# Adding the causal mask tile by tile, next to each score matmul, in two attention-like stages of a two-block decoder

### What does this kernel compute?

```python
# differential attention: 8 heads, two components c, blocks of 128 queries
s = jnp.einsum('bhcqd,bhckd->bhcqk', q_blk, k).astype(jnp.float32)
s = jnp.where(kpos[None, :] <= qpos[:, None], s, -jnp.inf)
p = jax.nn.softmax(s, axis=-1)

# state-space branch: 32 heads, two chunks of 128 tokens
cs = jnp.cumsum(a, axis=-1)
diff = cs[..., :, None] - cs[..., None, :]
mask = jnp.tril(jnp.ones((t, t), dtype=bool))
decay = jnp.where(mask, jnp.exp(jnp.where(mask, diff, 0.0)), 0.0)
scores = cb[:, :, :, None] * decay
```

### Which lines change?

In `diff_scores`, the mask of a component is added right after that component's score matmul; before, both score matmuls came first and then both masks. In `quad`, the one mask matmul of 512 columns for four heads becomes four of 128 columns, each behind its head's matmul; every head's matmul now begins a new accumulation (`start=True`).

```diff
@@ diff_scores
                 for c in range(2):
                     rows = slice(64 * c, 64 * c + 64)
                     mm(s[:, c, 0:(t + 1) * P], d_q[rows, h, t * P:(t + 1) * P], d_k[rows, h, 0:(t + 1) * P],
                        start=True, stop=False)
-                for c in range(2):
                     last = mm(s[:, c, t * P:(t + 1) * P], ident_b[:], later_b[:], start=False, stop=True)
                 last.then_inc(da["s"], 1)
@@ quad
                     for i in range(4):
                         h = 8 * g + 4 * q + i
                         mm(ps[:, 5, i * P:(i + 1) * P], da_m[:, t * SSD_HEADS + h:t * SSD_HEADS + h + 1].to_broadcast([P, P]), upto_m,
-                           start=i == 0, stop=False)
-                    last = mm(ps[:, 5, :].rearrange("p (h l) -> p h l", h=4), later_b[:], ident_b[:].unsqueeze(1).to_broadcast([P, 4, P]),
-                              start=False, stop=True)
+                           start=True, stop=False)
+                        last = mm(ps[:, 5, i * P:(i + 1) * P], later_b[:], ident_b[:], start=False, stop=True)
                     last.then_inc(sa["c"], 1)
```

### Where does the old version spend its time?

How to read it: one execution, slowest core, us unless ns; L and a number is a source line. 1 busy time by engine, 2 the same in 40 slices (tenths; PEclk the granted TensorE clock), 3 DMA queues, 4 the chain that set the end, 5 groups by cost and what they waited for, 6 DMA issues and landing times. The chain is left out here.

```text
span 1756.3 us, 32288 instructions
## 1 busy us (share of the span) xinstructions
PE 1582.0 (90%) x12136; PEld 1369.0 (78%) x12136; DVE 1138.0 (65%) x1769; ACT 891.4 (51%) x1699; POOL 290.3 (17%) x333
## 2 busy tenths in 40 slices
PE   6996899997998999989877779898989989789999
PEld 4986788886885888879766667777867977678888
DVE  4574666765364676665999965657567555456675
ACT  3323644456255544446766665454465455354443
POOL 3000311121000311123755500002100003031101
PEclk9998999998796999988988889999989988999999
DMA  6221355443721455533332332223434324135552
GB/s 272 77 94 47 125 188 192 176 164 115 168 73 49 168 179 181 191 144 121 121 118 97 120 113 80 103 94 132 162 96 166 115 99 144 71 126 187 192 179 84
DMA packets 35313, 233.69 MB, mean 133 GB/s; under 512 B 3840, under 2 KB 6912, under 8 KB 7936
## 3 DMA queue, kind: packets, MB, share of 16 engines
q1 hardware_dynamic: 30816, 223.75, 35.6%
q10 hardware_dynamic: 3216, 4.19, 1.5%
q0 software_dynamic: 1168, 4.20, 0.8%
HBM read 227.93 MB, written 4.19 MB: 132 GB/s over the span
## 5 line engine op out<-in xcount | busy, mean ns | idle before, releaser
L362 PE MATMUL ps<-xa_hi,w_hi 128*128 128x256 f32 x1680 | 628.7, 379 | 85.4 <-issue 24.2
L1389 DVE TENSOR_TENSOR w_lo<-raw,w_hi 128x1024 bf16<-128x1024 f32 x420 | 538.7, 1283 | 192.4 <-ACT w_hi L866 190.1
L866 ACT CAST w_hi<-raw 128x1024 fp32r<-128x1024 f32 x420 | 437.8, 1044 | 357.8 <-PE ps L364 176.5
L364 PE MATMUL ps<-xa_bf,w_lo 128*128 128x256 bf16 x1680 | 493.1, 293 | 0.0
L363 PE MATMUL ps<-xa_lo,w_hi 128*128 128x256 f32 x1680 | 479.8, 286 | 0.0
L362 PEld LDWEIGHTS ps<-xa_hi,w_hi 128*128 128x128 f32 x1680 | 353.5, 210 | 96.7 <-issue 80.5
L363 PEld LDWEIGHTS ps<-xa_lo,w_hi 128*128 128x128 f32 x1680 | 340.4, 203 | 0.7
L362 PE MATMUL ps<-xb_hi,w_hi 128*128 128x256 f32 x704 | 262.5, 378 | 17.7 <-DVE xb_lo L1402 6.7
L390 PE MATMUL ps<-xb_hi,w_hi 128*128 128x256 f32 x768 | 274.0, 363 | 0.0
L364 PEld LDWEIGHTS ps<-xa_bf,w_lo 128*128 128x128 bf16 x1680 | 165.9, 99 | 72.7
L392 PE MATMUL ps<-xb_bf,w_lo 128*128 128x256 bf16 x768 | 217.0, 283 | 0.0
(11 more groups left out here) (270 smaller groups left out, 2345.1 us busy)
## 6 DMA issues: line engine op xcount, KB each, us to landing
raw<-weights SPq DMA_DIRECT2D x210, 1024.0 KB, 4.8
band<-arena ACTq DMA_DIRECT2D x1, 3072.0 KB, 34.0
arena<-band POOLq DMA_DIRECT2D x8, 256.0 KB, 3.3
arena<-gla_masks SPq DMA_DIRECT2D x1, 1088.0 KB, 15.2
H<-x_t SPq DMA_DIRECT2D x1, 1024.0 KB, 4.9
arena<-mem_t POOLq DMA_DIRECT2D x1, 1024.0 KB, 5.2
arena<-band POOLq DMA_DIRECT2D x8, 128.0 KB, 2.6
out_t<-H ACTq DMA_DIRECT2D x8, 128.0 KB, 2.0
```

The lines of the kernel that those rows point to most:

```text
L362: mm(ps[:, bank, 0:T], w_hi[:, s, k], X.hi[:, k], start=k == 0, stop=False)
L364: last = mm(ps[:, bank, 0:T], w_lo[:, s, k], X.bf[:, k], start=False, stop=k == KC - 1)
L866: nc.scalar.copy(w_hi[:, j % HI_SLOTS].rearrange("p k n -> p (k n)"), raw[:, j // 2 % RING, j % 2]).then_inc(hi_done, 1)
L1389: TT(w_lo[:, j % HI_SLOTS].rearrange("p k n -> p (k n)"), raw[:, j // 2 % RING, j % 2], w_hi[:, j % HI_SLOTS].rearrange("p k n -> p (k n)" ...
```

### How fast was the old version?

| | |
|---|---|
| time, median of 3 | 1758.07 us (1752.44 to 1758.19) |
| profiled execution, its own time | 1758.07 us |
| its span in the trace | 1756.3 us |
| PE (TensorE matmul) busy | 1582.0 us, 90% |
| PEld (TensorE weight load) busy | 1369.0 us, 78% |
| DVE (VectorE) busy | 1138.0 us, 65% |
| ACT (ScalarE) busy | 891.4 us, 51% |
| POOL (GpSimd) busy | 290.3 us, 17% |
| calls of `diff_scores` | within 468 to 551 us |
| calls of `quad` | within 1056 to 1202 us |

### What was expected?

The prediction took TensorE's stream to set the pace where the change acts. A quad gain of 1 to 1.8 us and an attention cost of 0 to +1 us summed to about -0.5 us: 1757.5 us, range 1750 to 1766.

### Faster or slower?

The edit cost 0.77% of the run time.

The kernel after the change takes 1770.24 us (median of 4 runs, 1767.61 to 1771.73), the kernel before 1755.73 us in 4 runs (1752.44 to 1758.19): ratio 1.0077, 95% interval [1.0057, 1.0096], so by the ratio about 13.5 us slower (the two medians lie 14.5 us apart). That lies above the forecast range, and the kernel is slower by more than 0.5%.

A forecast was written before the change was run, and what follows sets the result against it.

The forecast's parts named there:

- TensorE sets the pace there: Where the change acts, TensorE runs back to back and ScalarE waits 33.4 us for masks; added TensorE time counts nearly fully.
- the attention's four matmuls in another order: Differential attention, `diff_scores`: same four matmuls reordered, masks 0.06 us each, put at 0 to +1 us for 16 calls.
- a quad gains 1 to 1.8 us in all: State-space branch: a quad falls from 1.31 us to 1.20 or 1.25 us, saving 1.8 or 1 us over 16 quads.
- The price of a narrow mask: Quads: a 128-column bf16 mask behind two f32 records holds TensorE's stream only 0.04 us, its weight load hidden.
- The rival that was named: Quads: a narrow mask costs as much as an f32 record, 0.136 us, +5 us; slower by over 0.5%: chance 0.10.
- the strongest way to the other side: F32/bf16 switches expose weight loads: quads +5 us, attention +2 to +4 us, about 1766 us; slower by over 0.5%: 0.10.
- exposed weight loads in the attention: Differential attention: 16 to 32 switches between f32 and bf16 weights each expose a load, +2 to +4 us more.

### Why was the prediction wrong?

The main cause of the 13.5 us is the full-height mask between the two score matmuls of `diff_scores`. The change in that function alone made the kernel slower by 0.70% [0.53, 0.87] (about 12 us), and with masks of 64 rows in the same order, which leave out half of the mask's sum, 0.10% [0.01, 0.20] was left. Two things are lost in each of 16 calls:

- *The overlap of the two components.* Their score matmuls use array rows 0 to 63 and 64 to 127. Before, they ran side by side: four records in 0.43 us at 128 keys and 0.63 us at 256. With both components put on rows 0 to 63, and the two masks still behind both, they took 0.64 and 1.06 us, and that alone made the kernel slower by 0.48% [0.32, 0.65]. After the change the mask, which needs all rows, stands between them, and the second component starts only after it.
- *One more change between 64 and 128 rows.* A call after the change takes 0.30 us more than one that has only lost the overlap (1.06 against 0.76 us, 1.49 against 1.18 us). Of this, 0.20 us is a second wait before a mask: after the change two records of 128 columns hold a mask back for 0.42 us, twice in a call, 0.84 us, where four in a row on the same rows held it back for 0.64 us. The other 0.10 us is the second component's start 0.15 us after the first mask, less 0.05 us by which the last mask holds its successor back more briefly. With 64-row masks both losses are gone: a call takes 0.48 us at 128 keys and 0.69 us at 256.

Together: 0.55 + 0.21 + 0.30 = 1.06 us at 128 keys, and 0.76 + 0.42 + 0.31 = 1.49 us at 256. In half of the calls at 256 keys before, TensorE then waited for VectorE anyway (1.12 us to its next work), which hid a part. Over all calls TensorE's stretch from the first score matmul to its next other work went from 16.5 to 26.8 us; with the overlap alone taken away it was 21.0 us. The Trainium skill, "TensorEngine Tiling (Array Packing)", Tiling Modes, Key Properties, says that different tiles of the array can load weights and multiply in parallel, and that a change of the tiling mode drains TensorE. The trace agrees with the first (0.43 us side by side, 0.64 us on the same rows); the 0.30 us a call for one more change of height fits the second, but no run here tells a drain from another cost of that change.

Some 1.5 us more in the same stage lie outside the calls (11.8 against 10.3 us). In the 20 us from the first score matmul the granted clock fell from 0.66 to 0.60 on average, as the stretch at the lower level (1.2 GHz) lasted longer. It was 0.60 with the change in `diff_scores` alone and 0.59 with both components on the same rows, but 0.66 with 64-row masks and with the change in the quads alone, so it goes with the longer calls. A call at the lower level also loses more (at 128 keys 0.83 us, from 0.92 to 1.75, against 0.51 us). The clock's share was not isolated:

```profile
468.00:488.00 20.00, 18.46 (x107) 16.11 (x106) 8.88 (x24) 6.16 (x19) 0.00 (x0) 0.66 0.41 123
...
463.00:483.00 20.00, 18.48 (x87) 15.61 (x86) 7.23 (x22) 5.39 (x18) 0.00 (x0) 0.60 0.42 127
```

(The busy time in stretches before and after; the number behind POOL's, 0.66 and 0.60, is the granted clock.)

Point by point:

- *That TensorE sets the pace there and its added time counts nearly in full*: right. The calls' 10.3 us and the quads' 2.7 us make 13.0 of 13.5 us. That they agree so closely is in part luck: 1.5 us are lost outside the calls and 1.4 us come back between the two stages, for a reason that no run shows.
- *That the attention's four matmuls in another order cost 0 to +1 us*: wrong, and the step that failed: the 16 calls took 10.3 us more. It priced the matmuls one by one as if they ran in line, and took the 0.06 us between two adjacent masks for the price of a mask between two score matmuls. The trace of before had the sign: four records at 256 columns held the next matmul back by only 0.20 us more than four at 128 columns (0.63 against 0.43 us). On the same rows the same step measures 0.42 us (1.06 against 0.64 us). The form 64*128 in the record and the row slices in the code say why.
- *That a quad gains 1 to 1.8 us in all*: wrong in sign, +2.7 us by the trace, and with the change in the quads alone the kernel was 0.25% [0.15, 0.34] slower. The price of a narrow mask was taken from a chunk of weights at 128 columns, where a group of two f32 records and a bf16 product takes 0.30 us and the bf16 product is followed by the next high product after 0.04 us. That is the distance between two starts, and not what the product adds. In the first quad, eight f32 records take 0.90 us (1056.11 to 1057.01), 0.225 us a pair; a group with its mask takes 0.335 us, not 0.30. So a narrow mask adds 0.11 us between heads, as much as an f32 record (0.1125 us). The start was mis-sized too: the quad before was put at 1.31 us, with 1.09 us for the eight records by the chain of waits, but from start to start they take 0.90 to 1.00 us in the 16 quads. From a quad's first record to the chunk's second high product, 1.40 us became 1.60 us. The rival that was named, a narrow mask as dear as an f32 record, is what happened, at a lower price: it was put at +5 us, with 0.136 us a record, and 2.7 us came; two of the 16 quads show none of it, as the chunk behind them waits for VectorE (3.23 us before and after).
- *That the strongest way to the other side ends at 1766 us*: it had the mechanism of the quads, at +5 us, and 2 to 4 us for exposed weight loads in the attention. With 64-row masks the switches between f32 and bf16 stayed and the loss went, so those loads are not what cost. The lost overlap and the change of the array's height were not in it, and so the range ended too low.

### What carries over to other kernels?

Matmuls on different halves of TensorE's rows are worth what they overlap with: keep them next to each other, and put work of another height behind all of them, or give it the same 64 rows (measured here only with half of the mask left out). When small matmuls are reordered, price the group by its distance from first start to next work, and compare two widths: if twice the columns add less than they add to the same matmuls in line (0.20 against 0.42 us here), the group overlaps and the order matters. In the quads, one mask of 512 columns with one weight load was 0.20 us cheaper than four of 128 columns with four loads (1.40 against 1.60 us).

### What was unexpected on the hardware?

With masks that use only the 64 rows of their component the instructions were issued as score, mask, score, mask. In a call at 128 keys the records show the first scores from 488.86 us on, all four score records started by 489.07 us, and both masks only from 489.18 us: the second component's scores started ahead of the first one's mask. So in this trace the order held within each half of the array's rows and not across the halves. The Trainium skill, "TensorE: Matmul & The Clock Gate", Part 3 (Packing small matmuls — row/col tiling), says that matmuls start and end in program order; this trace differs as to the starts, and the measurement decides here.
